# Expert outputs scaled by their gates and scatter-added straight into the output rows

## The chip, the cores and the metric

The kernel runs on one core of a Trainium2 chip. The number that counts is the device time of one execution in microseconds (us). The core has a matrix engine (TensorE, PE in the profile; its weight loads are the row PEld), a vector engine (VectorE, DVE), a scalar engine (ScalarE, ACT), a general engine (GpSimd, POOL) and a synchronizing engine (SyncE, SP). All of them share 16 DMA engines, which move data between the chip's memory (HBM) and the on-chip buffer (SBUF). SP and ACT issue plain DMAs; POOL issues the indirect ones, which gather or scatter rows by an index list.

## The reference

One decoder layer over 1024 tokens of width 1024, all in float32. The change lies in the last stage alone, the mixture of experts (with its sort and padding cut down to what they compute):

```python
# x: (1024 tokens, 1024) after attention; h = RMSNorm(x)
gate = g_gate[:, None] * top_p            # two weights for a token
expert_id = g_sel[:, None] * 8 + top_i    # its two experts, of 32
# tokens sorted by expert into blocks of 128 rows; an empty row names token n_tok, weight 0
def expert_block(xb, e):
    a  = xb @ w_gate[e]                   # 1024 -> 512
    bb = xb @ w_up[e]
    return (jax.nn.silu(a) * bb) @ w_down[e]
y = zeros.at[buf_tok].add(y_rows * buf_w[:, None])
x = x + y[:n_tok]
```

There are 2048 pairs of a token and an expert, on average 64 for an expert, so one block of 128 rows holds an expert's tokens here and about half of its rows are empty.

## The kernel before

The kernel is written as stages that follow each other, each with one instruction list for each engine, ordered by hand and tied together by semaphores: norm and first projection, projection, attention, merge of the branches, output projection and routing (`output_and_route`, from L1155), and experts (`route_and_experts`, from L1588, with the class `ExpertBlocks`, from L1394).

`output_and_route` forms x1 = x + merged @ w_o in eight tiles of 128 tokens, stores each tile in the DRAM scratch `x1_dram` (L1213; the trace calls it x_scratch), stores the normed rows in `h2_dram` (h_scratch), and chooses the experts.

`route_and_experts` first turns the choice into a table by one-hot products on PE: `slot_hot` says which row of a block a pair takes, `block_row` holds the token's row number in the column of its expert, and the 16 products of L1889 give, for each of the 128 rows of each of the 32 blocks, the row of h2 to gather (`row_idx`) and the row of `y_dram` to write (`y_idx`, which has 2048 rows: the first choices of all tokens, then the second). On DVE `weights_of_tokens` (L1775 to L1780) forms the two gates of each token, in `gates`.

Then 32 blocks run, one for each expert. A step of the loop is 18.07 us long and holds, on the engines:

- SP loads the six 1 MB halves of the expert's three matrices into `raw` (L1443), each as soon as DVE has split the same half of the expert before.
- ACT (L1500) and DVE (L1504) split each half into an upper and a lower part, `w_hi` and `w_lo`, since a float32 product is made of three faster products.
- PE turns the gathered rows (L1483), multiplies them by the gate and up matrices (24 products each, L106 to L108, three for each of 8 parts), turns the hidden rows (L1541) and multiplies them by the down matrix (24 products).
- ACT copies the result from PSUM to `y` (L1571), and POOL scatters it to `y_dram` by an indirect DMA (L1474). POOL also gathers the rows of the blocks to come (L1462).

The order of each engine around the change is that of its instruction list, which `step` and `ahead` write out. For an expert with more than 128 tokens there are further blocks, in the function `overflow` of each engine; `beyond_blocks` on DVE works out how many, and `beyond_main` (L1628) reads that count and skips the body where it is zero, as it is here: 32 scatters ran.

After the last block there is a last part: SP has loaded x1 back into `raw` (L1579) during the last blocks; when all scatters have landed it loads the two y rows of each token, tile by tile (L1667, 8 loads of 1 MB); DVE adds gate times y to x1 twice for each tile (L1879); and ACT stores each tile to the output (L1756).

Of the kernel before, what the change touches and what calls it, by code (L numbers as in the profile page):

```python
# [14 lines left out]
P = 128  # L15
# [819 lines left out]
def keep_warm(nc, blank, ps, times):  # L835

    for _ in range(times):
        nc.tensor.matmul(ps, blank[:, 0:P], blank[:], start=True, stop=True)
# [555 lines left out]
class ExpertBlocks:  # L1394
# [14 lines left out]
    def __init__(self, nc, m, soft, w_gate, w_up, w_down, h2_dram, y_dram, row_idx, y_idx, ident, raw, slots, psum):  # L1409
        self.nc, self.slots, self.row_idx, self.y_idx, self.ident = nc, slots, row_idx, y_idx, ident  # L1410
        self.h2_dram, self.y_dram = h2_dram, y_dram
        self.w = (w_gate, w_up, w_down)
        self.raw = raw
        self.w_hi = m.sb("w_hi", [P, 6, self.HALF], F32R)
# [3 lines left out]
        self.y_row_of = [m.sb(f"y_row_of{b}", [P, 1], U32) for b in range(slots)]  # L1418
# [12 lines left out]
        self.rows_cleared, self.row_ready, self.y_row_ready = m.sem("rows_cleared"), m.sem("row_ready"), m.sem("y_row_ready")  # L1431
# [34 lines left out]
    def store_y(self, pool, i, b, n, column):  # L1466
        stored_due = held_value(pool, n * 16)
        wait(pool, self.stored[b], stored_due)
        self.nc.gpsimd.tensor_copy(self.y_row_of[b][:], self.y_idx[:, bass.ds(column, 1)]).then_inc(self.y_row_ready, 1)
        rows_due, copies_due = held_value(pool, i + 1), held_value(pool, i + 1)  # L1470
        pool.wait_ge(self.rows_cleared, 1)
        pool.wait_ge(self.y_row_ready, rows_due)
        pool.wait_ge(self.y_copied, copies_due)
        pool.indirect_dma_start(out=self.y_dram,  # L1474
                                out_offset=bass.IndirectOffsetOnAxis(ap=self.y_row_of[b][:, 0:1], axis=0),
                                in_=self.y[:, b, :], in_offset=None, bounds_check=2 * S - 1, oob_is_err=False
                                ).then_inc(self.stored[b], 16)
# [96 lines left out]
def x1_into_raw(sp, x, blocks_done, x1_dram, raw, loaded, times):  # L1574

    tiles = x1_dram.rearrange("(h t p) d -> h p t d", h=4, p=P)
    for h in range(4):
        sp.wait_ge(x.w_lo_done[h], blocks_done)
        sp.dma_start(raw[:, h, :].rearrange("p (t d) -> p t d", d=D), tiles[h]).then_inc(loaded, 16)  # L1579
    sp.wait_ge(loaded, 16 * 4 * times)  # L1580
# [7 lines left out]
def route_and_experts(nc, soft, r, w_gate, w_up, w_down, row_idx, y_idx, gates, over, raw, h2_dram, x1_dram, y_dram, out):  # L1588
# [7 lines left out]
    with ExitStack() as ctx:  # L1596
# [6 lines left out]
        vacant, y_row, is_second = (m.sb(n, [P, NB]) for n in ("vacant", "y_row", "is_second"))  # L1603
        count, more, end, begin = (m.sb(n, [P, E]) for n in ("count", "more", "end", "begin"))
        over_f = m.sb("over_f", [P, 1 + MOST])
# [4 lines left out]
        beyond_ps = psum[3][:, 0, 0:MOST]  # L1610
        ended = r.pick[:].rearrange("p k t e -> p (k t) e")
        near, exp_done = m.sem("near"), m.sem("exp_done")
        link_sem, chosen_done, ranked, counted = m.sem("link"), m.sem("chosen_done"), m.sem("ranked"), m.sem("counted")
        x1_loaded = m.sem("x1_loaded")
        hot_done, tabled, idx_ready = m.sem("hot_done"), m.sem("tabled"), m.sem("idx_ready")
        beyond_hot, beyond_tabled, counts_held = m.sem("beyond_hot"), m.sem("beyond_tabled"), m.sem("counts_held")
        blank, blanked = m.sb("blank", [P, NW], F16), m.sem("blanked")
        x = ExpertBlocks(nc, m, soft, w_gate, w_up, w_down, h2_dram, y_dram, row_idx, y_idx, r.ident, raw, 2,
                         psum)
# [18 lines left out]
        def _(sp):  # L1638
# [24 lines left out]
            for b in range(2):  # L1663
                sp.wait_ge(x.stored[b], 16 * E // 2)
# [352 lines left out]
```

## Time and profile before

| | us |
|---|---|
| median of 3 runs | 1440.46 |
| lowest and highest | 1437.11, 1440.53 |
| the profiled execution | 1438.14 |
| its span, first to last instruction | 1436.3 |
| PE busy | 1336.5 (93%) |
| DVE busy | 858.0 (60%) |
| ACT busy | 726.8 (51%) |
| POOL busy | 211.3 (15%) |

The profile describes one execution. The busy times of engines overlap each other, so they don't add up to the span; which engine sets the time differs from stage to stage. The expert loop takes about 790 to 1400 us of the span, and the last part the 37 us after it.

### The profile page before, as it was taken

Reading aid. Unit: us, or ns where it says so; the run is one execution under the profiler, and the core shown is the slowest. Engines: PE = TensorE matmul, PEld = TensorE weight load, DVE = VectorE, ACT = ScalarE, POOL = GpSimd, SP = SyncE. Lnnn points to the kernel's source line nnn. Section 1 sums busy time; section 2 is a strip of 40 time slices with the busy share of each in tenths; the row PEclk is TensorE's granted clock in tenths of the full one; section 3 lists DMA queues with packets and bytes.
Section 4 is the critical chain, followed back from the end, with each engine's and each line's share of the span. In section 5 each row is a group of like instructions: output and inputs, shape, how many; then the busy total and the mean of one; then the engine's idle time right before and its main releaser. Section 6 shows DMA issues by size and latency. Waiting matters only on the chain. (4 is left out here: it accounts for less than half of the span.)

```text
span 1436.3 us, 18614 instructions
## 1 busy us (share of the span) xinstructions
PE 1336.5 (93%) x6666; PEld 1101.1 (77%) x6666; DVE 858.0 (60%) x987; ACT 726.8 (51%) x820; POOL 211.3 (15%) x161
## 2 busy tenths in 40 slices
PE   8899999999789998999999799999999999999970
PEld 5778888888688887787887588888888888888850
DVE  4401111610266563655346698888888888888875
ACT  5412111222176665212433577777777777777730
POOL 0200000000193000000000222222222222222100
PEclk9999999999999999999999899999999999999995
DMA  6221111221201001353532899999999999999958
GB/s 221 81 103 67 46 57 44 88 102 52 95 33 31 0 0 46 111 146 123 170 132 81 344 367 376 373 376 378 375 384 380 382 383 379 379 378 377 369 203 351
DMA packets 78524, 300.95 MB, mean 210 GB/s; under 512 B 17808, under 2 KB 19216, under 8 KB 53904
## 3 DMA queue, kind: packets, MB, share of 16 engines
q1 hardware_dynamic: 62352, 268.89, 50.6%
q0 software_dynamic: 9216, 16.80, 3.1%
q10 hardware_dynamic: 6912, 14.68, 2.6%
q8 instruction: 27, 0.44, 0.1%
q14 instruction: 17, 0.14, 0.0%
HBM read 277.26 MB, written 39.85 MB: 221 GB/s over the span
## 5 line engine op out<-in xcount | busy, mean ns | idle before, releaser
L1504 DVE TENSOR_TENSOR moe_w_lo<-raw,moe_w_hi 128x2048 fp32r<-128x2048 f32 x192 | 430.7, 2283 | 43.2 <-ACT moe_w_hi L1500 43.2
L1500 ACT CAST moe_w_hi<-raw 128x2048 fp32r<-128x2048 f32 x192 | 356.5, 1909 | 8.2 <-DMA raw<-in_w_exp_gate_dram 6.7
L166 DVE TENSOR_TENSOR w_in_lo<-w_in_raw,w_in_hi 128x1024 f32 (+1 forms) x26 | 31.9, 1225 | 230.6 <-ACT w_in_hi L156 229.3
L106 PE MATMUL proj_acc_ps<-w_in_hi,h_hi 128*128 x384 | 149.6, 389 | 0.0
L107 PE MATMUL proj_acc_ps<-w_in_hi,h_lo 128*128 x384 | 149.4, 389 | 0.0
L108 PE MATMUL proj_acc_ps<-w_in_lo,h_hi 128*128 x384 | 149.4, 389 | 0.0
L1474 POOL DMA_INDIRECT y_scratch<-moe_y,moe_y_row_of x32 | 59.3, 1853 | 416.1 <-ACT moe_y L1571 416.1
L106 PE MATMUL moe_gate_ps<-moe_w_hi,moe_xt_hi 128*128 128x512 f32 x256 | 103.8, 405 | 2.0 <-DVE moe_xt_lo L1494 2.0
L106 PE MATMUL moe_up_ps<-moe_w_hi,moe_xt_hi 128*128 128x512 f32 x256 | 103.6, 405 | 0.0
L106 PE MATMUL moe_y_ps<-moe_w_hi,moe_ht_hi 128*128 128x512 f32 x256 | 101.6, 397 | 2.1 <-DVE moe_ht_lo L1551 2.1
L108 PE MATMUL moe_y_ps<-moe_w_lo,moe_ht_hi 128*128 128x512 f32 x256 | 101.7, 397 | 0.0
L107 PE MATMUL moe_y_ps<-moe_w_hi,moe_ht_lo 128*128 128x512 f32 x256 | 101.7, 397 | 0.0
L108 PE MATMUL moe_gate_ps<-moe_w_lo,moe_xt_hi 128*128 128x512 f32 x256 | 101.3, 396 | 0.0
L107 PE MATMUL moe_up_ps<-moe_w_hi,moe_xt_lo 128*128 128x512 f32 x256 | 100.9, 394 | 0.0
L107 PE MATMUL moe_gate_ps<-moe_w_hi,moe_xt_lo 128*128 128x512 f32 x256 | 100.9, 394 | 0.0
L108 PE MATMUL moe_up_ps<-moe_w_lo,moe_xt_hi 128*128 128x512 f32 x256 | 100.9, 394 | 0.0
L383 ACT ACTIVATE proj_staged<-proj_acc_ps 128x512 f32<-128x512 f32 x32 | 19.1, 598 | 138.7 <-PE proj_acc_ps L108 138.7
L1547 ACT CAST moe_ht_hi<-moe_ht_ps 128x512 fp32r<-128x512 f32 x32 | 18.8, 587 | 130.8 <-PE moe_ht_ps L1541 130.8
L106 PEld LDWEIGHTS proj_acc_ps<-w_in_hi,h_hi 128*128 128x128 f32 x384 | 72.1, 188 | 15.4 <-issue 0.5
L107 PEld LDWEIGHTS proj_acc_ps<-w_in_hi,h_lo 128*128 128x128 f32 x384 | 72.1, 188 | 15.0
L108 PEld LDWEIGHTS proj_acc_ps<-w_in_lo,h_hi 128*128 128x128 f32 x384 | 72.1, 188 | 14.8
L752 PE MATMUL attn_out_ps<-attn_v_st,attn_prob_t 128*128 128x64 f32 x576 | 71.3, 269 | 1.1 <-POOL attn_v_st L545 1.1
(278 smaller groups left out, 2590.8 us busy)
## 6 DMA issues: line engine op xcount, KB each, us to landing
raw<-in_w_exp_gate_dram SPq DMA_DIRECT2D x64, 1024.0 KB, 9.7
raw<-in_w_exp_up_dram SPq DMA_DIRECT2D x64, 1024.0 KB, 8.0
raw<-in_w_exp_down_dram SPq DMA_DIRECT2D x64, 1024.0 KB, 7.7
w_in_raw<-in_w_in_dram SPq DMA_DIRECT2D x30, 512.0 KB, 3.5
merge_gate<-gates_scratch SPq DMA_DIRECT2D x32, 256.0 KB, 3.4
gates_scratch<-proj_staged ACTq DMA_DIRECT2D x24, 256.0 KB, 2.4
moe_w_hi<-y_scratch SPq DMA_DIRECT2D x6, 1024.0 KB, 10.8
norm_x<-in_x_dram SPq DMA_DIRECT2D x8, 512.0 KB, 11.1
```

The source lines that it names most:

```text
L106: nc.tensor.matmul(out, a_hi, b_hi, start=first, stop=False)
L107: nc.tensor.matmul(out, a_lo, b_hi, start=False, stop=False)
L108: return nc.tensor.matmul(out, a_hi, b_lo, start=False, stop=last)
L166: eng.tensor_tensor(self.lo[:, c % 2, q * self.SL:(q + 1) * self.SL, :], self.raw[:, q % 2] if raw is None else raw, self.hi[:, c % 2, q * ...
L383: nc.scalar.activation(staged[:, t % 2, :], acc[t % 4][:], func).then_inc(evacuated, 1)
L752: last = nc.tensor.matmul(out[t % 2][:, 0, h], prob_t[:, i % 2, j, :], v_st[:, j, h], start=(j == 0), stop=(j == ORDER[t]))
L1474: pool.indirect_dma_start(out=self.y_dram, out_offset=bass.IndirectOffsetOnAxis(ap=self.y_row_of[b][:, 0:1], axis=0), in_=self.y[:, b, :], ...
L1500: self.nc.scalar.copy(self.w_hi[:, h, :], self.raw[:, h, :]).then_inc(self.w_hi_done[h], 1)
L1504: eng.tensor_tensor(self.w_lo[:, h, :], self.raw[:, h, :], self.w_hi[:, h, :].bitcast(F32), ALU.subtract).then_inc(self.w_lo_done[h], 1)
L1547: self.nc.scalar.copy(self.ht_hi[:], self.ht_ps[:]).then_inc(self.h_hi_done, 1)
```

## The change

The pass at the end is gone. `output_and_route` stores x1 into the output itself. The copy of a block's result from PSUM multiplies each row by its gate, and the scatter of POOL adds the row to the output row of its token, in the DMA (`compute_op=ALU.add`). Each such scatter waits until the one before it has landed, since two experts can name the same token.

For this each row of each block needs its gate. POOL cuts the gates into three float16 pieces whose sum is the float32 number (the second and third scaled by 2^11 and 2^22), multiplies them into the one-hot choice, and PE makes a table of 3 x 32 columns from them by 16 further products between blocks 0 and 1; DVE joins the pieces to `gate_rows`. The zeros that PE multiplies to stay warm now lie in the same buffer as these columns. On DVE block 0's lower part of x comes before `weights_of_tokens`, and that before the lower parts of the up matrix. Of `beyond_blocks` only the count is worked out ahead of the branch. The word `blank_read` guards the shared buffer, `gates_held` the PSUM bank.

```diff
-    def store_y(self, pool, i, b, n, column):
-        stored_due = held_value(pool, n * 16)
-        wait(pool, self.stored[b], stored_due)
-        self.nc.gpsimd.tensor_copy(self.y_row_of[b][:], self.y_idx[:, bass.ds(column, 1)]).then_inc(self.y_row_ready, 1)
...
-        pool.indirect_dma_start(out=self.y_dram,
...
+    def add_y(self, pool, i, b, n, column, previous):
+
+        previous_due = held_value(pool, previous[1] * 16)
         pool.wait_ge(self.rows_cleared, 1)
...
+        wait(pool, self.stored[previous[0]], previous_due)
+        self.nc.gpsimd.tensor_copy(self.out_row_of[b][:], self.row_idx[:, bass.ds(column, 1)]
+                                   ).then_inc(self.out_row_ready, 1)
+        due, copied_due = held_value(pool, i + 1), held_value(pool, i + 1)
+        pool.wait_ge(self.x1_stored, 16 * TT)
+        pool.wait_ge(self.out_row_ready, due)
+        pool.wait_ge(self.y_copied, copied_due)
+        pool.indirect_dma_start(out=self.out,
+                                out_offset=bass.IndirectOffsetOnAxis(ap=self.out_row_of[b][:, 0:1], axis=0),
+                                in_=self.y[:, b, :], in_offset=None, bounds_check=S - 1, oob_is_err=False,
+                                compute_op=ALU.add).then_inc(self.stored[b], 16)
...
-        self.nc.scalar.copy(self.y[:, b, :], self.y_ps[:].rearrange("p c n -> p (c n)")).then_inc(self.y_copied, 1)
...
+        self.nc.scalar.activation(self.y[:, b, :], self.y_ps[:].rearrange("p c n -> p (c n)"), ACT.Copy,
+                                  scale=self.gate_rows[:, bass.ds(i, 1)]).then_inc(self.y_copied, 1)
...
-            sp.wait_ge(r.x1_stored, 16 * TT)
-            x1_into_raw(sp, x, E, x1_dram, raw, x1_loaded, 1)
...
-            for b in range(2):
-                sp.wait_ge(x.stored[b], 16 * E // 2)
-            y_rows = y_dram.rearrange("(k t p) d -> t p k d", k=2, p=P)
-            for t in range(TT):
-                sp.dma_start(y_of(t), y_rows[t]).then_inc(y_loaded[t], 16)
...
+            def cut_gates():
+
+                link = Chain(pool, cut_chain)
+                rest = gates[:].rearrange("p k t -> p (k t)")
+                pool.wait_ge(gates_done, 1)
+                for n in range(PIECES):
+                    link(nc.gpsimd.tensor_copy(gate_piece[:, n], rest))
+                    if n < PIECES - 1:
+                        link(nc.gpsimd.tensor_tensor(rest, rest, gate_piece[:, n], ALU.subtract))
+                        link(nc.gpsimd.tensor_scalar(rest, rest, STEP, None, ALU.mult))
+                pool.wait_ge(blank_read, 1)
+                for n in range(PIECES):
+                    nc.gpsimd.tensor_tensor(gate_hot[:, :, :, n * E:(n + 1) * E].rearrange("p k t e -> p (k t) e"),
+                                            r.chosen[:].rearrange("p k t e -> p (k t) e"), wide(gate_piece[:, n], E),
+                                            ALU.mult).then_inc(gates_cut, 1)
...
             x.gather(pool, 1, 1, 1)
+            cut_gates()
             x.gather(pool, 2, 0, 2)
...
             for i in range(E - 4, E):
-                x.store_y(pool, i, i % 2, i // 2, i)
+                x.add_y(pool, i, i % 2, i // 2, i, (1 - i % 2, (i + 1) // 2))
+            for b in range(2):
+                pool.wait_ge(x.stored[b], 16 * E // 2)
...
-            act.wait_ge(x1_loaded, 16 * 4)
-            for t in range(TT):
-                act.wait_ge(added, t + 1)
-                act.dma_start(out[0, t * P:(t + 1) * P, :], x1[:, t, :]).then_inc(out_stored, 16)
-            act.wait_ge(out_stored, 16 * TT)
...
+            def join_gates(ps, cols, n):
+
+                piece = [ps[:, j * n:(j + 1) * n] for j in range(PIECES)]
+                link(v.tensor_copy(gate_low[:, cols], piece[2]))
+                link(v.scalar_tensor_tensor(out=gate_low[:, cols], in0=gate_low[:, cols], scalar=1.0 / STEP, in1=piece[1],
+                                            op0=ALU.mult, op1=ALU.add))
+                v.scalar_tensor_tensor(out=gate_rows[:, cols], in0=gate_low[:, cols], scalar=1.0 / STEP, in1=piece[0],
+                                       op0=ALU.mult, op1=ALU.add).then_inc(gates_held, 1)
...
-            for h in range(4):
+            for h in range(2):
                 x.w_lower(dve, 0, h)
+            x.x_lower(dve, 0, 0)
             weights_of_tokens()
-            x.x_lower(dve, 0, 0)
+            for h in range(2, 4):
+                x.w_lower(dve, 0, h)
             step(0, first=True)
             ahead(1, 1)
+            dve.wait_ge(gates_tabled, 1)
+            join_gates(gate_ps, slice(0, E), E)
             step(1)
...
-            beyond_blocks()
+            beyond_count()
...
-                for k, done in ((0, first), (1, added)):
-                    v.scalar_tensor_tensor(out=x1[:, t, :], in0=y[:, k, :], scalar=gates[:, k, t:t + 1],
-                                           in1=x1[:, t, :], op0=ALU.mult, op1=ALU.add).then_inc(done, 1)
...
             step(0, 0, 0, first=True)
+            pe.wait_ge(gates_cut, PIECES)
+            table(gate_ps, gate_hot, range(TT), True, True).then_inc(gates_tabled, 1)
+            pe.wait_ge(gates_held, 1)
             step(1, 1, 0)
...
-        output_and_route(nc, consts, quarters, x, norm2_g, w_rg, w_re, mt_hi, mt_lo, x1_dram, h2_dram, b_rg, b_re, r)
+        output_and_route(nc, consts, quarters, x, norm2_g, w_rg, w_re, mt_hi, mt_lo, out[0], h2_dram, b_rg, b_re, r)
```

On DVE, at the start of the expert stage, the list stood like this before (`moe_w_lo` are the lower parts of weight halves, the number in `moe_w_hi_done` the half; `moe_xt_lo` the lower part of the turned rows of x):

```order
L1504 TENSOR_TENSOR moe_w_lo<-raw,moe_w_hi 128x2048 [waits moe_w_hi_done1]
L1504 TENSOR_TENSOR moe_w_lo<-raw,moe_w_hi 128x2048 [waits moe_w_hi_done2]
L1504 TENSOR_TENSOR moe_w_lo<-raw,moe_w_hi 128x2048 [waits moe_w_hi_done3]
L1775 TENSOR_REDUCE moe_g_sum<-route_g_exp 128x8 [waits moe_exp_done]
L1776 RECIPROCAL moe_g_gate<-moe_g_sum 128x8 [waits moe_link]
L1777 TENSOR_SCALAR moe_total<-route_ratio 128x8 [waits moe_link]
L1778 RECIPROCAL moe_total<-moe_total 128x8 [waits moe_link]
L1779 TENSOR_TENSOR gates<-moe_g_gate,moe_total 128x8 [waits moe_link]
L1780 TENSOR_TENSOR gates<-gates,route_ratio 128x8 [waits moe_link]
L1494 TENSOR_TENSOR moe_xt_lo<-moe_xt_ps,moe_xt_hi 128x1024 [waits norm_blanked,moe_link]
```

The same stretch of DVE's list now, from the second half of block 0's gate matrix to block 0's hidden rows (the six rows between L1792 and L1797 are those of `weights_of_tokens`, of which the first and the last stand here):

```order
L1510 TENSOR_TENSOR moe_w_lo<-raw,moe_w_hi 128x2048 [waits moe_w_hi_done1]
L1500 TENSOR_TENSOR moe_xt_lo<-moe_xt_ps,moe_xt_hi 128x1024 [waits norm_rstd_done]
L1792 TENSOR_REDUCE moe_g_sum<-route_g_exp 128x8 [waits moe_exp_done]
...
L1797 TENSOR_TENSOR gates<-gates,route_ratio 128x8 [waits moe_link]
L1510 TENSOR_TENSOR moe_w_lo<-raw,moe_w_hi 128x2048 [waits moe_w_hi_done2]
L1510 TENSOR_TENSOR moe_w_lo<-raw,moe_w_hi 128x2048 [waits moe_w_hi_done3]
...
L1510 TENSOR_TENSOR moe_w_lo<-raw,moe_w_hi 128x2048 [waits moe_w_hi_done1]
L1784 COPY moe_vacant<-moe_ht_ps 128x32 [waits moe_gates_tabled]
L1785 SCALAR_TENSOR_TENSOR moe_vacant<-moe_vacant,moe_ht_ps 128x32 [waits moe_link]
L1787 SCALAR_TENSOR_TENSOR moe_gate_rows<-moe_vacant,moe_ht_ps 128x32 [waits moe_link]
L1538 TENSOR_TENSOR moe_hid<-moe_up_ps,moe_act 128x128x4 [waits moe_used3,norm_var_done]
```

The lower part of x stands ahead of the two halves of the up matrix and of the gates, and three small operations that wait for PE's new table stand behind block 1's second gate half and ahead of block 0's hidden rows.

On PE, between the last product of block 0's up matrix and the first of block 1's gate matrix, there are now 16 products of 96 columns, the first behind POOL's pieces, and block 1 waits for DVE's joined table:

```order
L106 MATMUL moe_up_ps<-moe_w_hi,moe_xt_hi 128x512
L107 MATMUL moe_up_ps<-moe_w_hi,moe_xt_lo 128x512
L108 MATMUL moe_up_ps<-moe_w_lo,moe_xt_hi 128x512
L1907 MATMUL moe_ht_ps<-moe_gate_hot,route_slot_hot 128x96 [waits moe_gates_cut]
L1907 MATMUL moe_ht_ps<-moe_gate_hot,route_slot_hot 128x96 x15
L106 MATMUL moe_gate_ps<-moe_w_hi,moe_xt_hi 128x512 [waits norm_var_done,moe_w_lo_done0,norm_dev_done,moe_gates_held]
```

Before, the first product of block 1 followed the last of block 0 at once; the two rows of L1907 and the wait `moe_gates_held` are new.

## Rows read from the trace of the kernel before

**Rows 1.** Stretch: us, PE, PEld, DVE, ACT, POOL busy, PEclk, DMA share, GB/s.

```profile
820.00:1380.00 560.00, 560.00 (x2602) 457.70 (x2601) 498.96 (x279) 427.25 (x309) 137.08 (x117) 1.00 0.98 373
1400.00:1437.00 37.00, 0.00 (x0) 0.00 (x0) 20.38 (x16) 0.00 (x0) 0.00 (x0) 0.50 0.87 341
1102.20:1120.27 18.07, 18.07 (x85) 14.77 (x85) 16.14 (x10) 13.84 (x11) 4.67 (x4) 1.00 0.98 378
```

**Rows 2.** Timeline of the end: start us, us, engine line operation.

```profile
1393.53 1.01 ACT L1571 COPY moe_y<-moe_y_ps 128x1024 f32<-128x1024 f32 x1 [7.07 <-PE moe_y_ps L108]
1395.40 1.66 POOL L1474 DMA_INDIRECT y_scratch<-moe_y,moe_y_row_of  x1 [15.73 <-ACT moe_y L1571]
...
1400.86 3.85 SPq L1667 DMA_DIRECT2D moe_w_hi<-y_scratch  x6
1408.98 24.59 ACTq L1756 DMA_DIRECT2D out_dram<-raw  x8
1430.60 2.60 DVE L1879 SCALAR_TENSOR_TENSOR raw<-moe_w_lo,gates,raw 128x1024 f32<-128x1024 f32 x2 [0.84 <-DMA moe_w_lo<-y_scratch]
```

**Rows 3.** Chain of waits at the end: start us, us, what.

```profile
1399.80 0.48 SPq L1631
1405.28 25.30 DMA moe_w_lo<-y_scratch
```

**Rows 4.** DMA issues: median us to landing, of 1395 to 1401, then of the whole.

```profile
y_scratch<-moe_y,moe_y_row_of POOLq DMA_INDIRECT x1, 3.9
...
y_scratch<-moe_y,moe_y_row_of POOLq DMA_INDIRECT x32, 9.7
```

**Rows 5.** DMA queues of the page (SP's is q1, POOL's q0), issues.

```profile
q1 hardware_dynamic: 62352, 268.89, 50.6%
q0 software_dynamic: 9216, 16.80, 3.1%
...
route_small<-in_shape_constants_dram SPq DMA_DIRECT2D x1, 34.0 KB, 1.9
```

**Rows 6.** GB/s in 40 slices of 1000 to 1100 us.

```profile
GB/s 410 388 415 397 379 328 331 390 419 410 411 347 336 308 357 406 401 429 382 365 403 360 403 405 398 382 372 383 311 377 405 418 385 362 370 367 410 395 405 411
```

**Rows 7.** Timeline of one block: a load of two halves, and ACT's casts.

```profile
1104.28 2.53 SPq L1443 DMA_DIRECT2D raw<-in_w_exp_up_dram  x2
1115.87 3.71 ACT L1500 CAST moe_w_hi<-raw 128x2048 fp32r<-128x2048 f32 x2
```

**Rows 8.** ACT's casts of 800 to 1436 us: busy us, mean ns, idle before, releaser.

```profile
L1500 ACT CAST moe_w_hi<-raw 128x2048 fp32r<-128x2048 f32 x191 | 354.6, 1909 | 1.5 <-DMA raw<-in_w_exp_up_dram 1.5
```

**Rows 9.** Timeline of blocks 0 and 1 on DVE and PE.

```profile
806.68 1.01 ACT L1490 CAST moe_xt_hi<-moe_xt_ps 128x1024 fp32r<-128x1024 f32 x1 [0.91 <-PE moe_xt_ps L1483]
808.01 0.18 DVE L1775 TENSOR_REDUCE moe_g_sum<-route_g_exp 128x8 f32<-128x32 f32 x1
809.31 1.22 DVE L1494 TENSOR_TENSOR moe_xt_lo<-moe_xt_ps,moe_xt_hi 128x1024 fp32r<-128x1024 f32 x1
810.79 0.47 PE L106 MATMUL moe_gate_ps<-moe_w_hi,moe_xt_hi 128*128 128x512 f32 x1 [1.99 <-DVE moe_xt_lo L1494]
822.40 2.28 DVE L1504 TENSOR_TENSOR moe_w_lo<-raw,moe_w_hi 128x2048 fp32r<-128x2048 f32 x1
822.89 0.39 PE L106 MATMUL moe_gate_ps<-moe_w_hi,moe_xt_hi 128*128 128x512 f32 x1
```

**Rows 10.** Durations near the added operations, on POOL, PE and ACT.

```profile
L558 POOL TENSOR_TENSOR pooled<-pooled,attn_ratio 128x16 f32<-128x16 f32 x4 | 0.9, 221 | 0.3
L555 POOL TENSOR_TENSOR pooled<-attn_run 128x1024 f32<-128x1024 f32 x3 | 7.2, 2394 | 0.2
...
790.19 0.53 PE L1889 MATMUL moe_y_ps<-route_block_row,route_slot_hot 128*128 128x32 f16 x14 [2.46 <-PEq L1161]
...
L921 ACT CAST mt_hi<-merge_turned_ps 128x512 fp32r<-128x512 f32 x9 | 5.3, 588 | 43.4 <-PE merge_turned_ps L1006 43.3
L915 ACT ACTIVATE pool_hi<-merge_mixed_ps,merge_pscale 128x512 fp32r<-128x512 f32 x4 | 2.7, 687 | 0.7 <-PE merge_mixed_ps L1014 0.5
```

More of the change, by code:

```diff
@@ L837, in keep_warm @@
     for _ in range(times):
-        nc.tensor.matmul(ps, blank[:, 0:P], blank[:], start=True, stop=True)
+        last = nc.tensor.matmul(ps, blank[:, 0:P], blank[:, 0:NW], start=True, stop=True)
+    return last
 def clear_released_semaphores(nc, pool):
@@ L1585, in psum_of_experts, with route_and_experts @@
             m.ps("y", [P, D // NW, NW]))
-def route_and_experts(nc, soft, r, w_gate, w_up, w_down, row_idx, y_idx, gates, over, raw, h2_dram, x1_dram, y_dram, out):
+def route_and_experts(nc, soft, r, w_gate, w_up, w_down, row_idx, gates, over, raw, h2_dram, out):
     with ExitStack() as ctx:
@@ L1602, in route_and_experts @@
         beyond_row = m.sb("beyond_row", [P, 2, TT, MOST], F16)
-        vacant, y_row, is_second = (m.sb(n, [P, NB]) for n in ("vacant", "y_row", "is_second"))
+        vacant, pair, is_second = (m.sb(n, [P, NB]) for n in ("vacant", "pair", "is_second"))
+        PIECES, STEP = 3, 2.0 ** 11
+        gate_rows, gate_low = m.sb("gate_rows", [P, NB]), vacant
+        gate_piece = m.sb("gate_piece", [P, PIECES, 2 * TT], F16)
+        gate_hot = m.sb("gate_hot", [P, 2, TT, PIECES * E], F16)
+        beyond_gate = gate_hot[:, :, :, 0:PIECES * MOST]
         count, more, end, begin = (m.sb(n, [P, E]) for n in ("count", "more", "end", "begin"))
-        over_f = m.sb("over_f", [P, 1 + MOST])
+        over_f = m.sb("over_f", [P, MOST])
         psum = psum_of_experts(m)
@@ L1787, in beyond_blocks @@
                 link(v.tensor_tensor_scan(end[:], r.ones[:, 0:E], more[:], 0.0, ALU.mult, ALU.add))
+                v.tensor_copy(over[:, 0:1], end[:, E - 1:E]).then_inc(count_ready, 1)
+            def beyond_blocks():
                 link(v.tensor_tensor(begin[:], end[:], more[:], ALU.subtract))
@@ L1808, in beyond_blocks @@
                                          wide(column[:, k], MOST), ALU.is_equal))
+                    for n in range(PIECES):
+                        link(v.tensor_tensor(beyond_gate[:, k, :, n * MOST:(n + 1) * MOST], beyond_row[:, k],
+                                             wide(gate_piece[:, n, k * TT:(k + 1) * TT], MOST), ALU.mult))
                     v.tensor_tensor(beyond_row[:, k], beyond_row[:, k], wide(r.to_row[:, k], MOST),
@@ L1926, in _ @@
             x.down(pe, E - 1)
[L1927 to L1929 removed]
             def overflow(n):
+                pe.wait_ge(x.h_lo_done, E)
+                pe.wait_ge(beyond_hot, 2)
+                table(beyond_gate_ps, beyond_gate, range(TT), True, True)
+                table(beyond_ps, beyond_row, range(TT), True, True).then_inc(beyond_tabled, 1)
                 pe.wait_ge(idx_ready, 2)
@@ L1981, in decoder_layer @@
         branches.close()
-        row_idx, y_idx, gates, over = held(
-            small, "left", ("row_idx", [P, NB], U32), ("y_idx", [P, NB], U32),
+        row_idx, gates, over = held(
+            small, "left", ("row_idx", [P, NB], U32),
             ("gates", [P, 2, TT], F32), ("over", [P, 1 + MOST], I32))
         r = Routing(Scope(nc, small, "route"))
-        output_and_route(nc, consts, quarters, x, norm2_g, w_rg, w_re, mt_hi, mt_lo, x1_dram, h2_dram, b_rg, b_re, r)
+        output_and_route(nc, consts, quarters, x, norm2_g, w_rg, w_re, mt_hi, mt_lo, out[0], h2_dram, b_rg, b_re, r)
         merged.close()
@@ L1989, in decoder_layer @@
         (raw,) = held(small, "left", ("raw", [P, 6, ExpertBlocks.HALF], F32))
-        route_and_experts(nc, soft, r, w_gate, w_up, w_down, row_idx, y_idx, gates, over, raw, h2_dram, x1_dram, y_dram, out)
+        route_and_experts(nc, soft, r, w_gate, w_up, w_down, row_idx, gates, over, raw, h2_dram, out)
 _INS = ["x", "norm1_g", "w_in", "q_norm_g", "k_norm_g", "w_attn_out", "w_pool_mix", "pool_scale", "w_pool_out", "w_o",
```

102 lines of the change are left out of this document (40 added, 62 removed).

## The prediction

> **What bounds the kernel now.** I read the busy times by stretch first. In the expert loop PE is busy for all of 560 us at full clock (PEclk 1.00) while DVE has 499 us, ACT 427 and POOL 137; in the last 37 us PE does nothing, DVE is busy for 20, and the DMA share is 0.87 [rows 1]. So the loop is PE's, a step of 18.07 us for an expert, and the end belongs to data movement. But the DMA engines are near their limit in the loop too: share 0.98 at 373 GB/s [rows 1].
>
> Then the timeline of the end. The last result is copied from PSUM until 1394.54, POOL's scatter starts at 1395.40, and SP's loads of the y rows go out from 1400.86; ACT issues the eighth output store 24.59 us after 1408.98, at 1433.6, and the span ends at 1436.3 [rows 2]. The chain of waits says what held this part: after SP's reading of the count at 1399.80, 25.30 us are the DMA of y rows, and the rest is small [rows 3]. The last scatter landed 3.9 us after its issue, at 1399.3 [rows 4]. All that follows it, 37.0 us of span, is the pass the change takes out.
>
> **The end, taken away.** Gone are eight loads of 1 MB, eight stores of 0.5 MB, sixteen DVE additions and four loads of x1. What now stands last is the scatter itself, then the wait for it on POOL and the reading of the block count. SP's same reading, from the start of it to the next DMA, took 1399.80 to 1400.86, 1.06 us [rows 2, 3]; I take 1.1 for POOL. The shorter `beyond_count` is ready long before that, since DVE begins it with its last weight half done, before the last products.
>
> The scatter adds now. The trace of before shows no adding DMA, so I bound it. An ordinary one of a block takes 3.1% of 1436.3 us over 64 POOL DMAs, 0.70 us of each engine [rows 5]. Below, the addition adds nothing, nor can it be a gain, as the same rows are written. Above, for the landing of the last one, it costs the 5.8 us by which a scatter in the loaded loop lands later than the last (9.7 against 3.9) [rows 4]. I take 1.4 us, twice the engine time of a plain scatter: one part for the read of the old rows and one for their way through.
>
> **The copy with a scale.** Two rows are near it: 128x512 from PSUM took 588 ns as a cast, and 687 ns as an ACTIVATE with a scale for each partition [rows 10]. For 1024 elements that is 0.2 us more. In the loop it is hidden, since ACT is busy for 13.84 of 18.07 us [rows 1]; without that cover it would be 32 x 0.2 = 6.4 us. At the end it is bare: +0.2.
>
> **The start of the loop, a gain.** DVE's lower part of x for block 0 started at 809.31, behind six operations of `weights_of_tokens` that start at 808.01; its input, ACT's cast, was done at 807.69 [rows 9]. Moved ahead of them it starts at 807.7, 1.6 us earlier, and PE's first product goes from 810.79 to 809.2. Late next would be the two up halves: the six small operations now end at 808.9 + 1.3 = 810.2, two lowers of 2.28 us end at 814.8. PE wants the first of them 24 products and 8 turns after 809.2, at 0.23 us and some 1 us in all, about 815.6. So they are hidden, by 0.8 us for the second and more, as it is wanted 2.7 us later still. SP's loads of block 1's up matrix go out about 6 us later, behind four others that fill the DMA engines meanwhile, and aren't wanted until block 0's down halves are split.
>
> **The gate table, a cost.** POOL can start to cut at 810.2. Seven operations of 128x16 at 0.22 us [rows 10] plus 0.1 for each semaphore are 2.2 us; three of 128x512 at half of 2394 ns [rows 10] are 3.6. The pieces are there at 816.0. PE asks for them when block 0 is over, 822.89 - 1.6 = 821.3. This wait costs nothing unless POOL takes twice as long. Queued behind it is the gather of block 2, which slips to about 816 and lands 9.7 to 10.5 us later; PE turns its rows 48 of the 72 products into block 1, about 12 us after 822.9. It has some 8 us left. The table itself: 14 products of 32 columns took 0.53 us [rows 10], so 16 of 96 take 0.6 to 1.8 us; I take 0.9, to 822.2.
>
> Then the new wait. The join stands on DVE behind the lower part of block 1's second gate half, which began at 822.40 and took 2.28 us [rows 9]. With everything 1.6 us earlier it ends at 823.1, and three operations at 0.22 us end at 823.75. PE, idle from 822.2, begins block 1 at 823.8 where it began at 822.89: +0.9 net of the gain. The table's products lie wholly in this wait. At best DVE is not late: -1.6 + 0.6 = -1.0. At worst ACT's casts of block 1 stay at their old time, bound by the loads: 824.68 + 0.75 - 822.89 = +2.5. All engines follow PE, so the shift stays to the end.
>
> **The DMAs of the loop.** Thirty scatters that add stand beside weight loads. SP's queue moved 268.89 MB in 50.6% of the span [rows 5], so a 1 MB half costs 2.8 us of every engine, six cost 17.0, and gather and scatter 0.7 each: 18.4, about the whole step. Yet single slices move 419 and 429 GB/s [rows 6] where the loop's mean is 373; at 419, the step's 6.8 MB take 16.3 us. So the room is between 0.36 us (the share's 2%) and 1.8. The added read is bounded by 0 and, in the forecast, 0.70 us. I hide it, since the loads have a reserve: the first up half, issued at 1104.28, is cast as the second of ACT's pair at about 1117.8 [rows 7], 13.5 us for a landing of about 8. And in the whole stretch from 800 us ACT waited 1.5 us for a load in 191 casts [rows 8]. Without room it costs 0.34 us a step (rival one). The new order of scatters, each after the last one's landing, costs nothing while a landing (9.7) stays under a step (18.07).
>
> The Trainium skill, DMA: Bandwidth & Descriptors, in the section SDMA does more than copy, says that the inline ADD unit reduces two streams element by element. By that rule the read side moves the block twice, 1.4 us for 0.7, which is my price; no row of before shows it.
>
> **Sum**, against the profiled execution (1438.14, span 1436.3): last scatter's landing 1399.3, start and table +0.9, copy +0.2, addition +1.4, POOL's closing +1.1: span 1402.9, so 33.4 less, and the execution 1404.7. The median of the runs is 2.3 us above the profiled one, the lowest 1.0 below it; I put the forecast between the two, at 1406.
>
> **Rivals.**
> One, the DMA engines have no room: the share of 0.98 [rows 1] speaks for it, the slices of 419 [rows 6] and the missing waits [rows 8] against it. Each of 30 steps grows by 0.70 - 0.36 = 0.34 us, 10 us, of which the loads' reserve of about 5 can hide a part: 1411 to 1416. With some more for the addition, up to 1425.
>
> Two, slower: an adding row holds its DMA engine until the old row has come back. A lone small transfer takes 1.9 us to land [rows 5]; an engine has about 4 filled rows of a block (64 over 16), so 7.6 us where the plain scatter has 0.7, of which the room hides at most 1.8. That is 5.1 us a step or more, 30 x 5.1 = 153, thus near 1560. It decides from 1.1 us a step on (33 over 30), that is, when an adding scatter costs each engine some 2.2 us or more (0.7, the least room of 0.36, and 1.1) or 3.6 by the wide room. For it speaks only that the trace shows none of these DMAs. Against it: plain packets of both queues overlap well enough for 373 GB/s. The Trainium skill, same page, section Two DMAs through the same engine are not ordered, tells of two read-modify-write packets where the second read before the first had written; by this rule they are pipelined, and the forecast stands.
>
> Three, the change gives little: the end goes, but the addition lands late and table, casts and gathers cost their worst: +2.5, +5.8 and 6.4 for the scaled copies if ACT was late after all. That is 1406 + 1.6 + 4.4 + 6.4 = 1418. It takes all three; alone each stays within 6 us of the forecast. Within 0.3% of before only a mix of one and two would end.
>
> **Chances.** Forecast (1400 to 1409) 0.70; rival one 0.14, rival three 0.04; a mix that ends within 0.3%, 4.3 us, of 1440.46 (about what a measurement of this kernel can tell from no change) 0.03; slower, rival two, 0.09. Faster is 0.70 + 0.14 + 0.04 = 0.88. Range: 1401 to 1420, which has most of the forecast, rival one's price and rival three.
>
> **What would show it.** The span ends 1 to 2 us after POOL's last scatter lands, with that landing 4 to 8 us after its issue. PE's first product of block 0 comes 1.6 us earlier, and before block 1 it idles near 1.6 us for DVE's join. The turns of x stay 18.07 us apart; a longer step, with ACT waiting for loads, is rival one or two, and the landing of the adding scatters in the loop (9.7 before; I expect 10 to 13) tells which. Wrong I'd be above all if ACT's casts waited for DMAs in every step.

## The result, and the profile after

The changed kernel takes 1427.51 us (median of 4 runs, 1425.85 to 1429.09); the kernel before, on the same chip, 1438.78. The ratio is 0.9922 with a 95% interval of 0.9905 to 0.9939: faster by 11 us or 0.8%, where I had forecast 33 and a range that ended at 1420. The profiled execution took 1427.95, its span is 1426.1.

The table puts the steps of the sum beside what the two traces show.

| step | forecast, us | measured, us | from |
|---|---|---|---|
| the pass at the end | gone | gone | no rows of it in the trace after |
| turn of block 2's rows of x | +0.9 | +1.4 | 834.63 to 836.03 |
| 29 steps from there to block 31's turn | 0 | +17.0 | 523.7 to 540.7 |
| from that turn to the issue of the last scatter | +0.2 | -0.2 | 37.05 to 36.87 |
| from its issue to its landing | +1.4 | +2.1 | 3.9 to 6.0 |
| from its landing to the end of the span | +1.1 | +6.5 | 1419.6 to 1426.1 |

The last landing of before, 1399.3, and the measured column make 1426.1, the whole span. Of the 23 us by which the span missed my 1402.9, 17 are in the loop, 5.4 in the closing.

First the page of the changed kernel, its engines' busy time and its queues (SP's is q1, POOL's q0), beside [rows 5].

```profile
PE 1348.5 (95%) x6666; PEld 1102.3 (77%) x6666; DVE 831.4 (58%) x947; ACT 732.8 (51%) x820; POOL 334.8 (23%) x171
...
q1 hardware_dynamic: 59088, 256.31, 48.9%
q0 software_dynamic: 9216, 16.81, 4.7%
```

POOL's queue moved the same 16.81 MB in the same 9216 packets, but these took 4.7% of 16 engines where they took 3.1%: 67.0 us against 44.5, 0.70 us more for each of 32 adding scatters. The doubling I had assumed is there to the digit. What I had wrong was whether the loop has room for it. The changed kernel's loop by stretch, with the columns of [rows 1]:

```profile
1010.00:1370.00 360.00, 351.74 (x1609) 280.01 (x1609) 310.34 (x174) 267.88 (x192) 173.02 (x75) 1.00 1.00 364
```

ACT's waits in the same stretch, with the columns of [rows 8]:

```profile
ACT moe_ht_hi L1553 <- PE moe_ht_ps L1547: 44.9, 20, 2.3
ACT moe_w_hi L1506 <- DMA raw<-in_w_exp_gate_dram: 33.3, 19, 2.0
ACT moe_w_hi L1506 <- DMA raw<-in_w_exp_up_dram: 14.9, 19, 1.0
```

And the DMA issues of 1000 to 1370 us, with the columns of [rows 4], SP's loads of the up matrices and POOL's scatters:

```profile
raw<-in_w_exp_up_dram SPq DMA_DIRECT2D x39, 1024.0 KB, 14.3
out_dram<-moe_y,moe_out_row_of POOLq DMA_INDIRECT x20, 10.7
```

PE is busy for 351.7 of 360 us where it was busy for all of it, and ACT waits for a load twice in every step, 48 us in this stretch, where [rows 8] had 1.5 us of waits in the whole loop. A load of the up matrix lands 14.3 us after its issue, and [rows 7] had 13.5 us to give. The scatters themselves land hardly later than before (10.7 against 9.7).

The turns of x tell when this begins. In the timeline of PE these are the turns of blocks 2 and 3, and of two blocks in the middle of the loop:

```profile
836.03 1.04 PE L1489 MATMUL moe_xt_ps<-route_ident,moe_rows 128*128 128x128 f32 x8
854.11 1.03 PE L1489 MATMUL moe_xt_ps<-route_ident,moe_rows 128*128 128x128 f32 x8
...
1019.42 1.03 PE L1489 MATMUL moe_xt_ps<-route_ident,moe_rows 128*128 128x128 f32 x8
1038.15 1.04 PE L1489 MATMUL moe_xt_ps<-route_ident,moe_rows 128*128 128x128 f32 x8
```

The first steps still take 18.08 us; the sixth and last so short ends at 944 us. After one more of 18.13 they take 18.5 to 19.2, on average 18.8. So the loads' reserve did what I had it do, for six steps, and then the step had the DMA engines' length.

### The profile page after: what moved, and what is told of

The parts are those of the page before. It is cut to its first block and busy times, and to the rows that moved or that the text cites. A ratio compares the mean times of both kernels' runs of the same rounds, so it can differ in the third digit from the quotient of the medians.

```text
span 1426.1 us, 18630 instructions
## 1 busy us (share of the span) xinstructions
PE 1348.5 (95%) x6666; PEld 1102.3 (77%) x6666; DVE 831.4 (58%) x947; ACT 732.8 (51%) x820; POOL 334.8 (23%) x171
## 3 DMA queue, kind: packets, MB, share of 16 engines
q0 software_dynamic: 9216, 16.81, 4.7%
## 5 line engine op out<-in xcount | busy, mean ns | idle before, releaser
L1510 DVE TENSOR_TENSOR moe_w_lo<-raw,moe_w_hi 128x2048 fp32r<-128x2048 f32 x192 | 436.2, 2291 | 74.1 <-ACT moe_w_hi L1506 74.1
L1480 POOL DMA_INDIRECT out_dram<-moe_y,moe_out_row_of x32 | 61.1, 1909 | 202.0 <-ACT moe_y L1577 202.0
L1465 POOL DMA_INDIRECT moe_rows<-h_scratch,moe_row_of x26 | 76.0, 2924 | 21.6 <-POOL moe_row_of L1460 21.6
L1474 POOL COPY moe_out_row_of<-row_idx 128x1 uint32 (+1 forms) x32 | 51.7, 1616 | 114.5 <-DMA out_dram<-moe_y,moe_out_row_of 114.5
```

The costliest lines, as they stand in the source:

```text
L1465: pool.indirect_dma_start(out=self.rows[:, b, :], out_offset=None, in_=self.h2_dram, in_offset=bass.IndirectOffsetOnAxis(ap=rows_of, axis= ...
L1474: self.nc.gpsimd.tensor_copy(self.out_row_of[b][:], self.row_idx[:, bass.ds(column, 1)]).then_inc(self.out_row_ready, 1)
L1480: pool.indirect_dma_start(out=self.out, out_offset=bass.IndirectOffsetOnAxis(ap=self.out_row_of[b][:, 0:1], axis=0), in_=self.y[:, b, :], ...
L1510: eng.tensor_tensor(self.w_lo[:, h, :], self.raw[:, h, :], self.w_hi[:, h, :].bitcast(F32), ALU.subtract).then_inc(self.w_lo_done[h], 1)
```

## Experiments

### Is it the addition?

```diff
                                 in_=self.y[:, b, :], in_offset=None, bounds_check=S - 1, oob_is_err=False,
-                                compute_op=ALU.add).then_inc(self.stored[b], 16)
+                                ).then_inc(self.stored[b], 16)
```

> The changed kernel with a plain scatter in place of the adding one: rows of the output are overwritten by gate times y instead of added to, all else (order, waits for the scatter before, gate table, closing) is as changed. Theory A (the read of the old rows takes DMA time that the loop does not have): the DMA queue of POOL falls from 4.7% to about 3.1% of 16 engines, steps go from 18.7 back to 18.07 us, ACT's waits for loads in the loop vanish (69.7 us to under 5), and the time is 15 to 19 us below the changed kernel, 1409 to 1413. Theory B (each scatter's wait for the one before it, with gathers queued behind, or the scaled copy, stretches the step): steps stay near 18.7 and the time within 4 us of 1427.5.

1412.22 us, ratio to before 0.981 (0.9782 to 0.9838). Steps are 18.04 to 18.08 us to the end, POOL's queue is back at 3.1%, and of ACT's waits only the two at the start are left. Its loop by stretch, and POOL's queue:

```profile
1010.00:1370.00 360.00, 360.00 (x1676) 294.47 (x1675) 322.00 (x181) 277.48 (x200) 87.92 (x77) 1.00 0.98 379
...
q0 software_dynamic: 9216, 16.80, 3.1%
```

So the scatters' waiting for each other, the scaled copy and the gate table have no part in the longer step: theory B falls, and the addition costs some 15 us of time.

### What does it cost in plain traffic?

Two kernels move the amount of plain traffic: one takes 0.25 MB a block out of the changed kernel, one puts as much into the kernel before.

```diff
+            cut = 0 if h != 5 or (isinstance(i, int) and i == 0) else self.HALF // 4
-            sp.dma_start(self.raw[:, h, :], src[:, (h % 2) * self.HALF:(h % 2 + 1) * self.HALF]
+            sp.dma_start(self.raw[:, h, cut:], src[:, (h % 2) * self.HALF + cut:(h % 2 + 1) * self.HALF]
```

> The changed kernel, adding scatter and all, with a quarter of the second half of the down matrix not loaded from block 1 on (0.25 MB less for a block; stale columns are used). Theory A (DMA engines full): it takes off what the addition put on, steps return to 18.07 to 18.2 us, the time is 13 to 19 us below the changed kernel. Theory B (the addition stretches the step by its order or latency): no change within 4 us.

1414.65 us, 0.9825 (0.98 to 0.9851). Steps of 18.04 to 18.08 us again.

```diff
...
                 x.load(sp, i, i, (0,))
                 x.load(sp, i - 1, i - 1, (2,))
+                wait(sp, spare_loaded, held_value(sp, i * 16 - 16))
+                sp.dma_start(spare[:], w_gate[0, i].rearrange("(p c) n -> p (c n)", p=P)[:, 0:NW]).then_inc(spare_loaded, 16)
                 x.load(sp, i, i, (1,))
...
```

> The kernel before with one more plain load of 0.25 MB for each block from 1 on (31 loads of a piece of the gate matrix into a spare tile that nobody reads). Theory A (the loop had almost no room): steps grow from 18.07 to about 18.7 us after some ten steps in which the loads' reserve drains, and the time is 12 to 18 us above before, 1451 to 1457. Theory B (the room of 1.8 us a step by the best slices is real, and it is the adding kind of packet that is dear): the time stays within 4 us of before.

1438.68 us, 1.0004 (0.9992 to 1.0016): no growth that the time shows. Here my theory fell in the form I had given it. Over these 31 steps the loop took a whole 0.25 MB more a step; so the 0.70 us that the addition adds to its own packets can't be its whole price. But the landing times tell more than the time does. The kernel before with the spare load, by stretch and then its loads of the up matrix among the DMA issues of 1000 to 1370 us, of 840 to 940 and of 1240 to 1340:

```profile
1010.00:1370.00 360.00, 359.97 (x1675) 294.09 (x1674) 323.49 (x180) 276.32 (x200) 114.16 (x76) 1.00 0.98 389
```

```profile
raw<-in_w_exp_up_dram SPq DMA_DIRECT2D x40, 1024.0 KB, 13.1
...
raw<-in_w_exp_up_dram SPq DMA_DIRECT2D x10, 1024.0 KB, 10.0
...
raw<-in_w_exp_up_dram SPq DMA_DIRECT2D x11, 1024.0 KB, 13.3
```

The changed kernel with the shorter load, by stretch:

```profile
1010.00:1370.00 360.00, 360.00 (x1676) 294.47 (x1675) 322.10 (x181) 277.07 (x200) 151.59 (x78) 1.00 0.99 363
```

Both have PE busy for all 360 us, but a load of the up matrix lands after 13.1 us in the one with the spare load and after 11.7 in the other, where it took 8 before. With the spare load this is a drift, from 10.0 us early in the loop to 13.3 late in it, against 13.5 to give; the last four steps, 18.05, 18.17, 18.06 and 18.30 us, are the first that leave the pattern of before. So the spare load was paid in part from the reserve, and the room is at most 0.25 MB a step; a longer loop might have grown. With 0.25 MB more in the one and 0.25 MB taken from the other both stand near the brim, which would mean that an adding scatter weighs as much as 0.5 MB of plain traffic. That gave the next two.

```diff
...
+                wait(sp, copied, held_value(sp, i * 16 - 16))
+                sp.dma_start(spare_dram, w_gate[0, i].rearrange("(p c) n -> p (c n)", p=P)[:, NW:2 * NW]).then_inc(copied, 16)
...
```

> The kernel before with two more plain transfers of 0.25 MB for each block from 1 on: the spare load of a_extra and a copy from DRAM to a DRAM scratch, neither read by anything. a_extra left the steps at 18.07 us, with ACT's waits for loads at 23 us. Theory A2 (the loop has room for some 0.25 MB of plain traffic a step, about 0.7 us of each DMA engine, and an adding scatter takes about twice that): with 0.5 MB steps grow to about 18.7 us and the time is 10 to 18 us above before. Theory B2 (there is room for plain traffic, and what stretches the changed kernel's step is that an adding packet blocks its engine): under 5 us above before.

1456.0 us, 1.0107 (1.0076 to 1.0138), 14 us above before. Its loop by stretch, ACT's waits for loads in it, and its loads of the up matrix among the DMA issues of 1000 to 1370 us:

```profile
1010.00:1370.00 360.00, 353.56 (x1619) 281.58 (x1618) 314.32 (x175) 269.54 (x193) 123.07 (x78) 1.00 0.99 395
```

```profile
ACT moe_w_hi L1500 <- DMA raw<-in_w_exp_up_dram: 34.2, 38, 1.3
ACT moe_w_hi L1500 <- DMA raw<-in_w_exp_gate_dram: 11.3, 19, 0.7
```

```profile
raw<-in_w_exp_up_dram SPq DMA_DIRECT2D x40, 1024.0 KB, 14.4
```

Steps of 18.69 us on average in the middle of the loop (18.81 in the changed kernel), after four short ones from block 2's turn on (six there); PE busy for 353.6 us (351.7), a load of the up matrix landing after 14.4 us (14.3), ACT waiting for loads in every step. With no addition in it, this kernel's loop is close to the changed kernel's. The last column shows that the equality isn't one of counted bytes: 395 GB/s here, 364 in the changed kernel. The 31 GB/s between them are 0.6 MB a step, about the 0.5 MB put in, so the profile's bytes don't hold what the addition costs. Half of the 0.5 MB was a copy from DRAM to DRAM; no run had two plain loads.

Nor do the times of packets hold it. SP's queue in the kernel with one spare load, beside 62352 packets, 268.89 MB and 50.6% in [rows 5]:

```profile
q1 hardware_dynamic: 66816, 277.02, 50.6%
```

It moved 8.1 MB more in the same share of the engines' time, and the loop's DMA share stayed at 0.98 while it went from 373 to 389 GB/s. So a packet's time here has waiting in it, and neither the share of 0.98 nor the time of a queue's packets is the price of a transfer. The 0.70 us that the addition's own packets take more is no such price either; how the effect of 0.5 MB comes about, by what is read and written or by engines that stand while a row is read, stays open.

```diff
                                 in_=self.y[:, b, :], in_offset=None, bounds_check=S - 1, oob_is_err=False,
-                                compute_op=ALU.add).then_inc(self.stored[b], 16)
+                                **({} if b else {'compute_op': ALU.add})).then_inc(self.stored[b], 16)
```

> The changed kernel, but blocks of odd number store their rows plainly over the output rows (their addition is left out), and only those of even number add. Theory A2: the added engine time is 0.7 us a step on average, which fits the room, so steps are 18.07 us and the time is that of a_plain, 1410 to 1414. If each adding scatter stalls the loads for itself, whatever the mean, half of the growth stays: 1419 to 1422.

1410.8 us, 0.9794 (0.9761 to 0.9828): steps of 18.04 to 18.08 us and the time of a_plain. In its loads it isn't free: those of the up matrix land after 8.2 us in 840 to 940 us and after 12.6 in 1240 to 1340. Half the additions cost no time, the other half all of it. That is a limit on the sum, not a delay that each adding scatter hands on to the loads. An engine held for a short time by each would add up in the same way, so the run doesn't rule that out.

### Do empty rows cost?

```diff
-        pool.indirect_dma_start(out=self.rows[:, b, :], out_offset=None, in_=self.h2_dram,
+        pool.indirect_dma_start(out=self.rows[0:96, b, :], out_offset=None, in_=self.h2_dram,
...
-                                in_=self.y[:, b, :], in_offset=None, bounds_check=S - 1, oob_is_err=False,
+                                in_=self.y[0:96, b, :], in_offset=None, bounds_check=S - 1, oob_is_err=False,
```

> The changed kernel with gather and adding scatter cut to the first 96 of a block's 128 rows (the other 32 are empty for every expert of this input, so nothing is left out of the result). Theory E (empty rows cost DMA time too, as small packets): steps shrink from 18.7 by 0.2 us or more, 1418 to 1424. Theory F (only filled rows cost): no change, 1425 to 1429.

1425.86 us, 0.9898 (0.9867 to 0.9929), steps of 18.72 us against 18.81. POOL's queue has 2048 packets fewer and the bytes are the same. The interval overlaps the changed kernel's (0.9905 to 0.9939), so the time doesn't tell; the steps, from one profile each, say 0.1 us at most. At the end, where nothing runs beside it, the last scatter landed 5.0 us after its issue, where those of all the other kernels with an adding scatter last took 5.9 or 6.0: there the empty rows do take time, 1 us.

### The closing

> The changed kernel with POOL's wait for the last two scatters moved from ahead of its reading of the block count to behind the skipped branch. Theory A (after the last landing at 1419.6 POOL reads the count and fetches the code behind the branch, one after the other): the span ends within 1 us of the last landing and the time falls by 4 to 6 us. Theory B (the landing is told to POOL late, or it is a fixed cost of ending on POOL): no change, within 1 us.

```diff
-            for b in range(2):
-                pool.wait_ge(x.stored[b], 16 * E // 2)
...
             beyond_main(pool, overflow)
+            for b in range(2):
+                pool.wait_ge(x.stored[b], 16 * E // 2)
```

1426.37 us, 0.9908 (0.9878 to 0.9938), which can't be told from the changed kernel. In its profile the last scatter is issued at 1418.95, lands after 6.0 us, and the span ends at 1430.7, 5.8 us later. Against 6.5 that is 0.7 us for count and branch: theory A falls.

> The changed kernel with SP, not POOL, waiting for the last scatters at the end; POOL goes past the branch to the end of its list as soon as it has issued the last one. a_close showed 5.9 us between the last landing and the end of the span with the count read early. Theory C (POOL has some 6 us of its own work at the end of its list, which follows its last wait): the span ends within 1.5 us of the last landing, 5 us less than the changed kernel, 1421 to 1424. Theory D (the 6 us belong to the landing of POOL's kind of DMA or to the end of any list): no change, 1426 to 1429.

```diff
-            for b in range(2):
-                pool.wait_ge(x.stored[b], 16 * E // 2)
...
             beyond_main(sp, overflow)
+            for b in range(2):
+                sp.wait_ge(x.stored[b], 16 * E // 2)
```

1423.53 us, 0.9883 (0.9853 to 0.9914), in the time of theory C, but by an interval that overlaps the changed kernel's. The last scatter in POOL's timeline, its landing in the list of DMA issues, and SP's wait for it:

```profile
1413.16 1.57 POOL L1480 DMA_INDIRECT out_dram<-moe_y,moe_out_row_of  x1 [10.05 <-ACT moe_y L1577]
```

```profile
out_dram<-moe_y,moe_out_row_of POOLq DMA_INDIRECT x1, 5.9
```

```profile
SPq L1663 <- DMA out_dram<-moe_y,moe_out_row_of: 10.2, 1, 10.2
```

It lands at 1419.1, and the span ends at 1421.9: 2.8 us, which is less than 6.5 but not C's 1.5. All kernels that end with POOL's wait have 5.8 to 6.7 us there (a_close 5.8; a_plain and b_half, with a plain scatter last, 6.6), all that end with SP's have 2.8 or 2.9. So POOL's way from its last wait to its end takes some 3 us more than SP's if it has read the count before (a_close), and 3.7 if not. What it does there no view shows.

### PE's stall ahead of block 1

In the changed kernel POOL's pieces came much later than I had worked out, and PE stood still for DVE's join. POOL, DVE and PE in the timeline of the changed kernel:

```profile
809.97 4.48 DVE L1510 TENSOR_TENSOR moe_w_lo<-raw,moe_w_hi 128x2048 fp32r<-128x2048 f32 x2
810.11 2.19 POOL L1671 CAST moe_gate_piece<-gates 128x16 f16<-128x16 f32 x1 [6.35 <-DVE gates L1797]
812.39 2.14 POOL L1673 TENSOR_TENSOR gates<-gates,moe_gate_piece 128x16 f32<-128x16 f32 x1
815.22 0.22 POOL L1673 TENSOR_TENSOR gates<-gates,moe_gate_piece 128x16 f32<-128x16 f32 x1
816.13 5.10 POOL L1677 TENSOR_TENSOR moe_gate_hot<-route_chosen,moe_gate_piece 128x512 f16<-128x512 f32 x3
...
821.29 0.85 PE L1907 MATMUL moe_ht_ps<-moe_gate_hot,route_slot_hot 128*128 128x96 f16 x16
824.32 0.50 PE L106 MATMUL moe_gate_ps<-moe_w_hi,moe_xt_hi 128*128 128x512 f32 x1 [2.17 <-DVE moe_gate_rows L1787]
```

The table's products follow POOL's last piece at once, so PE had just come to wait for it, and then 2.2 us pass until the gates are joined. `joined` below is true for block 1 alone.

```diff
                 x.into_hidden(pe, i, b, 0, 0)
+                if joined:
+                    pe.wait_ge(gates_held, 1)
                 if not first:
                     x.turn_h(pe, i - 1)
...
-            pe.wait_ge(gates_held, 1)
-            step(1, 1, 0)
+            step(1, 1, 0, joined=True)
```

> The changed kernel with PE's wait for the joined gates moved from ahead of block 1 to ahead of the turn of block 0's hidden rows, behind 12 products of block 1. Theory G (in a loop that DMA bounds, PE's stalls ahead of it cost nothing in the end): PE's idle 2.2 us before block 1 goes, but the loads' reserve drains that much sooner, and the time is within 1 us of the changed kernel. Theory H (the stall is carried to the end): 2 us less.

1427.52 us, 0.9904 (0.9887 to 0.992), beside a kernel before that was 3.5 us slower than in the first comparison.

> The same moved wait with the plain scatter of a_plain (the addition is left out), so that PE bounds the loop. Both theories expect the 2.2 us to come through here: 2 us less than a_plain, though the scatter of single runs (5 us) may hide it; the profile shows it by the spacing of the turns of blocks 1 and 2, 22.8 or 21.2 us in the runs before this, about 19 to 20 now.

1407.54 us, 0.976 (0.974 to 0.9779), against 0.981 (0.9782 to 0.9838) for a_plain. The stall is gone: the turns of blocks 1 and 2 are 19.74 us apart, where PE has no wait between table and block 1.

```profile
821.24 0.85 PE L1906 MATMUL moe_ht_ps<-moe_gate_hot,route_slot_hot 128*128 128x96 f16 x16
821.91 0.48 PE L106 MATMUL moe_gate_ps<-moe_w_hi,moe_xt_hi 128*128 128x512 f32 x1
```

> The changed kernel with both: SP waits for the last scatters (b_sp) and PE's wait for the joined gates is later (c_start). By theory G it equals b_sp, 4 us below the changed kernel, 1422 to 1425; by theory H 2 us less than that.

1421.64 us, 0.9854 (0.9838 to 0.9871). Beside c_start (0.9887 to 0.992), from which only the closing wait sets it apart, the intervals lie apart: SP's wait is worth some 6 us here, more than the 3.7 that the traces give it.

For the small differences, the changed kernel and three versions of it were then run side by side, with these expectations:

> The changed kernel again, unaltered, as the measure for the three beside it, since the kernel before moved by 3.5 us between calls (1438.8 to 1442.3). Ratio to before 0.991 to 0.993.

> c_start beside the changed kernel. Theory G (stalls ahead of a DMA-bound loop cost nothing in the end): within 1 us of d_after. Theory H (the 2.2 us stall is carried to the end): 1.5 to 3 us below it. c_start's profile spoke for H (from block 2's turn of x to block 31's it took 539.9 us against 540.7 and began 2.1 earlier), its median for G.

> b_sp beside the changed kernel: 3 to 4 us below d_after, the difference of the times from last landing to end (6.5 and 2.8 us).

> c_best beside the changed kernel: by theory G equal to d_sp, by theory H 5 to 7 us below d_after. Ratio to before 0.985 to 0.989.

| version | us | ratio to before | 95% interval |
|---|---|---|---|
| the changed kernel | 1428.67 | 0.9926 | 0.9911 to 0.9942 |
| join awaited later (d_start) | 1426.53 | 0.9908 | 0.9891 to 0.9925 |
| SP awaits the last scatters (d_sp) | 1424.79 | 0.9905 | 0.9889 to 0.9922 |
| both (d_best) | 1422.10 | 0.9886 | 0.9868 to 0.9904 |

Both together are faster than the changed kernel, the intervals lie apart: some 6 us, and 16 less than before. Each alone is 0.2% lower with intervals that overlap. For the stall that speaks for theory H, as did c_start's ratio (0.9904 against 0.9922), but it isn't settled: the length of the DMA-bound stretch from block 2's turn to block 31's varied between profiles of these kernels from 537.4 to 542.3 us, more than the 2 us in question.

## Why the prediction was wrong

**The end** came as worked out: nothing of the 37 us pass is left.

**The DMAs of the loop** are the step that failed. I had bounded the room between 0.36 and 1.8 us a step, put the added read at 0.70 and said "I hide it". The addition's own packets do take 0.70 us more of each engine. But in its effect on the loads an adding scatter equals some 0.5 MB of plain traffic (b_extra2, and a_less with a_extra), which at the 2.8 us of a 1 MB half is an estimated 1.4 us, twice what I charged. And the room is at most that of one 0.25 MB, 0.7 us by the same measure, since a_extra filled it; the slices of 419 GB/s, on which I leaned, were no measure of it, and the most that a loop here kept up was 395 (b_extra2). 1.4 against 0.7 gives the 0.7 us by which the step grew once the reserve was gone. As packet times have waiting in them, both may be too high; their difference is what the steps measure. The reserve is a stock, not room: it paid for six of the 29 steps. What I had named as the sign of being wrong came, ACT's casts waiting for DMAs in every step.

**Rival one** was therefore the mechanism, at twice its price: I gave it 0.34 us a step and 10 in all, and it was 0.73 in the later steps and 17 in all. Its chance of 0.14 was too low for a loop whose DMA share read 0.98. **Rival two** did not come at its size, 5.1 us a step: the scatters land at 10.7 us, within my 10 to 13. The Trainium skill, DMA: Bandwidth & Descriptors, in the section Two DMAs through the same engine are not ordered, has such packets pipelined, and the landing agrees with it. But 0.7 of the plain scatter and the estimated 1.4 make 2.1 us for each engine, just under the 2.2 from which I let rival two decide by the narrow room, so a smaller hold of the engines is not excluded.

**The closing** was priced at 1.1 us after SP's reading of the count, and was 6.5. When SP waits instead, 3.7 of it go and 2.8 stay (b_sp). Of the 3.7, count and branch on POOL are 0.7 (a_close) and some 3 are POOL's own. The step failed because I priced the instructions of the list and nothing else.

**The last landing** cost 2.1 where I took 1.4. The addition's part is 2.8: a_plain's plain scatter into the output landed after 3.2 us, 0.7 sooner than [rows 4]'s, and the changed kernel's after 6.0.

**The start** gave the gain (PE's first product 809.13, 1.66 us earlier than [rows 9], forecast 1.6) and cost 1.4 net, forecast 0.9. Inside it POOL's part was mis-sized: its cut ended at 821.2, not 816.0. Its first two small operations took 2.19 and 2.14 us, where [rows 10] have 0.22, and its three large ones 1.7 each, not 1.2. The first two end at 812.30 and 814.53, with the ends of DVE's two lower parts (812.2 and 814.4), whose pair stands above as one row of 4.48 us; later ones, beside an idle DVE, took 0.2. The Trainium skill, SBUF — State Buffer, in the section SBUF: two separate sides, says that a DVE operation with two inputs in SBUF and a POOL operation that reads SBUF exclude each other for the whole instruction. The ends of these rows agree; no run here tests it, so the cause of POOL's delay is not shown. Block 2's gather, for which I had some 8 us left, went out at 821.39, landed 8.1 us later and was needed at 836.03, so 6.5 were left.

**The scaled copy** took 1.11 us where the plain one took 1.01, half of what I charged.

## What to carry to other kernels

A DMA share near 1 with no engine waiting for loads leaves the question of room open: put a spare load of known size into the loop, then two, and read the loads' landing early and late in the loop. A dose at which it stays level fits; one at which it drifts towards the reserve is being paid from a stock. An adding scatter of float32 rows weighed three times its plain self in this loop (0.25 MB plain, some 0.5 MB more for the addition), though its own packets took only twice the time; take that as a first price elsewhere. And let an engine other than POOL wait for what lands last.

## What was not expected of the hardware

- An adding scatter of 64 rows of 4 KB weighs on the loop like a plain one and some 0.5 MB more of plain traffic (18.81 us a step against 18.69), though its packets take 1.4 us of each engine in place of 0.70.
- A plain scatter into the output that comes last lands 3.2 us after its issue, an adding one 6.0.
- Another 0.25 MB a step left the DMA share at 0.98 and SP's queue at 50.6% of the engines' time, while the loop went from 373 to 389 GB/s.
- A span that ends with POOL's wait for a DMA runs 5.8 to 6.7 us beyond the landing, with SP's 2.8 or 2.9.
- POOL's small operations took 2.2 us in place of 0.2 beside DVE's float32 subtractions; in the changed loop its copies of row numbers took up to 2.8 us too, where a_plain's mostly took 0.2. POOL waits there anyway.
